# Weight slices laid out contiguous per partition in a two-layer encoder trunk on eight cores

### What does this kernel compute?

```python
for layer in range(DEPTH):
    hn = rmsnorm(h, norm_mix_g[layer])
    if layer % 2 == 0:
        mix = conv_pool_mixer(hn, cp_w_in[j], ..., cp_w_out[j])   # z = hn @ w_in; conv | pool; @ w_out
    else:
        mix = hgrn2_mixer(hn, hg_w_in[j], ..., hg_w_out[j])       # q, f, i, g = split(hn @ w_in); @ w_out
    h = h + mix
    h = h + swiglu_ffn(rmsnorm(h, norm_ffn_g[layer]), w1, w3, w2)  # (silu(h @ w1) * (h @ w3)) @ w2
return rmsnorm(h, final_g)
```

### Which lines change?

The host now stores every weight except `cp_pool_w` as slices of 128 output columns. In a slice, partition p holds its rows p, 128 + p, 256 + p, ... side by side, so that one partition's share of a slice is contiguous in HBM: 4 KB for a matrix with 1024 rows, 11 KB for `w2`. The pattern of the load changes with it. What lands in SBUF, the rings, the order and the waits are the same.

```diff
-    w_in0 = dram("cp_w_in", [D, 1536])
+    w_in0 = dram("cp_w_in", [12, 128, D])
...
-    w1 = dram("ffn_w1", [2, D, DFF])
-    w3 = dram("ffn_w3", [2, D, DFF])
-    w2 = dram("ffn_w2", [2, DFF, D])
+    w1 = dram("ffn_w1", [2, NJ, 128, D])
+    w3 = dram("ffn_w3", [2, NJ, 128, D])
+    w2 = dram("ffn_w2", [2, 8, 128, DFF])
...
-                pool.dma_start(out=out, in_=src.rearrange("(kc p) m -> p kc m", p=128)).then_inc(landed[i].h, landed[i].mark(*key, by=16))
+                pool.dma_start(out=out, in_=src.rearrange("p (kc m) -> p kc m", m=128)).then_inc(landed[i].h, landed[i].mark(*key, by=16))
...
-                    load(r22, w22, w22_in, w2[l][:, mo * 128:(mo + 1) * 128], (o_mm, m, "ffn", l, mo, 1), m, "w2", l, mo)
+                    load(r22, w22, w22_in, w2[l, mo], (o_mm, m, "ffn", l, mo, 1), m, "w2", l, mo)
...
+def _slices(w):
+
+    w = np.asarray(w, np.float32)
+    *lead, k, n = w.shape
+    w = w.reshape(*lead, k // 128, 128, n // 128, 128)
+    return np.ascontiguousarray(np.moveaxis(w, (-2, -3, -4), (-4, -3, -2))).reshape(*lead, n // 128, 128, k)
```

More of the change, by code:

```diff
@@ L86, in build @@
     inv_d = dram("invcnt", [128, NP * 4 * 16])
-    w_in0 = dram("cp_w_in", [D, 1536])
+    w_in0 = dram("cp_w_in", [12, 128, D])
     pool_w = dram("cp_pool_w", [4, 128, 128])
-    w_out0 = dram("cp_w_out", [D, D])
-    hg_in = dram("hg_w_in", [D, 4096])
-    hg_out = dram("hg_w_out", [D, D])
-    w1 = dram("ffn_w1", [2, D, DFF])
-    w3 = dram("ffn_w3", [2, D, DFF])
-    w2 = dram("ffn_w2", [2, DFF, D])
+    w_out0 = dram("cp_w_out", [8, 128, D])
+    hg_in = dram("hg_w_in", [32, 128, D])
+    hg_out = dram("hg_w_out", [8, 128, D])
+    w1 = dram("ffn_w1", [2, NJ, 128, D])
+    w3 = dram("ffn_w3", [2, NJ, 128, D])
+    w2 = dram("ffn_w2", [2, 8, 128, DFF])
     y = nc.dram_tensor("y", [NFULL * T, D], F32, kind="ExternalOutput").ap()
@@ L868, in w_ffn @@
                 for j in range(NJ):
-                    js = slice(j * 128, (j + 1) * 128)
-                    load(r8, w8, w8_in, w1[l][:, js], (f_mm, m, l, j, 1, "a"), m, "w1", l, j)
-                    load(r8, w8, w8_in, w3[l][:, js], (f_mm, m, l, j, 1, "b"), m, "w3", l, j)
+                    load(r8, w8, w8_in, w1[l, j], (f_mm, m, l, j, 1, "a"), m, "w1", l, j)
+                    load(r8, w8, w8_in, w3[l, j], (f_mm, m, l, j, 1, "b"), m, "w3", l, j)
                 for mo in range(8):
-                    load(r22, w22, w22_in, w2[l][:, mo * 128:(mo + 1) * 128], (o_mm, m, "ffn", l, mo, 1), m, "w2", l, mo)
+                    load(r22, w22, w22_in, w2[l, mo], (o_mm, m, "ffn", l, mo, 1), m, "w2", l, mo)
             def w_out(m, l, src):
                 for mo in range(8):
-                    load(r8, w8, w8_in, src[:, mo * 128:(mo + 1) * 128], (o_mm, m, "mix", l, mo, 1), m, "out", l, mo)
+                    load(r8, w8, w8_in, src[mo], (o_mm, m, "mix", l, mo, 1), m, "out", l, mo)
             for m in range(NP):
                 for j in range(4):
-                    load(r8, w8, w8_in, w_in0[:, 512 + j * 128:512 + (j + 1) * 128], (g_mm, m, "gate", j, 1), m, "gate", j)
-                    load(r8, w8, w8_in, w_in0[:, j * 128:(j + 1) * 128], (g_mm, m, "val", j, 1), m, "val", j)
+                    load(r8, w8, w8_in, w_in0[4 + j], (g_mm, m, "gate", j, 1), m, "gate", j)
+                    load(r8, w8, w8_in, w_in0[j], (g_mm, m, "val", j, 1), m, "val", j)
                 for j in range(4):
-                    load(r8, w8, w8_in, w_in0[:, 1024 + j * 128:1024 + (j + 1) * 128], (g_mm, m, "u", j, 1), m, "u", j)
+                    load(r8, w8, w8_in, w_in0[8 + j], (g_mm, m, "u", j, 1), m, "u", j)
                 for g in range(4):
@@ L889, in pool_program @@
                 for s, part, h in hg_order(m):
-                    c0 = {"q": 0, "f": 1024, "i": 2048, "g": 3072}[part] + h * 128
-                    load(r8, w8, w8_in, hg_in[:, c0:c0 + 128], (h_mm, m, s, part, h), m, s, part, h)
+                    c0 = {"q": 0, "f": 8, "i": 16, "g": 24}[part] + h
+                    load(r8, w8, w8_in, hg_in[c0], (h_mm, m, s, part, h), m, s, part, h)
                 if MODES[m] == "full":
@@ L985, in make_in_maps @@
         "par": par,
[L986 to L990, removed]
+        "cp_w_in": _slices(inp["cp_w_in"][0]), "cp_pool_w": np.ascontiguousarray(inp["cp_pool_w"][0]),
+        "cp_w_out": _slices(inp["cp_w_out"][0]), "hg_w_in": _slices(inp["hg_w_in"][0]),
+        "hg_w_out": _slices(inp["hg_w_out"][0]),
+        "ffn_w1": _slices(inp["ffn_w1"]), "ffn_w3": _slices(inp["ffn_w3"]),
+        "ffn_w2": _slices(inp["ffn_w2"]),
     }
```

### Where does the old version spend its time?

The page is one execution under the profiler, slowest core; times in us unless marked ns, Lnnn a source line. Parts: engine busy times, 40 slices in busy tenths (PEclk is TensorE's granted clock), DMA queues, the critical chain, the costliest instruction groups (busy, mean ns, idle before and its releaser), DMA issues.

```text
span 3497.5 us, 38822 instructions; the slowest of 8 cores (3455.9 to 3497.5 us)
## 1 busy us (share of the span) xinstructions
PE 2725.7 (78%) x14304; PEld 1323.3 (38%) x14304; DVE 1239.1 (35%) x1575; ACT 939.4 (27%) x1444; POOL 559.5 (16%) x625
## 2 busy tenths in 40 slices
PE   5769995587998648699975559986779986566997
PEld 3324443332443433234433334433324433432443
DVE  2641124454212445431135442112632124554112
ACT  3231123422211342221044432103231114443111
POOL 1012121001211200112121202110012112110210
PEclk8889997698999869899986769996989998677998
DMA  6057697215668741368783726673057679563864
GB/s 94 1 49 73 64 92 68 55 13 49 61 65 86 70 70 13 34 60 81 74 84 38 73 25 64 63 85 97 7 49 67 63 73 86 48 58 30 75 62 82
DMA packets 720422, 209.87 MB, mean 60 GB/s; under 512 B 713328, under 2 KB 713584, under 8 KB 720240
## 3 DMA queue, kind: packets, MB, share of 16 engines
q0 software_dynamic: 712320, 179.87, 55.2%
q1 hardware_dynamic: 7920, 27.50, 2.4%
HBM read 378.77 MB, written 8.39 MB: 111 GB/s over the span
## 4 chain that ended last, share of the span: by engine, by line
PE 64%; DVE 16%; ACT 9%; DMA 6%; issue 5%; DVEq 0%; ACTq 0%; SPq 0%; POOLq 0%
PE ps L278 55%; PE ps L362 4%; DVE hn L662 3%; DMA w<-ffn_w 3%; DMA xs<-xp 2%; DVE Cb L770 2%; DVE St L819 1%; PE ps L329 1%; DVE St L823 1%; PE ps L273 1%; DVE diag L685 1%; ACT sqr L502 1%; ACT FL L602 1%; ACT Sbf L626 1%; DVE tA L697 1%
## 5 line engine op out<-in xcount | busy, mean ns | idle before, releaser
L278 PE MATMUL ps<-hn,w 128*128 128x512 bf16 (+1 forms) x6400 | 1364.0, 375 | 36.4 <-DVE hn L662 36.4
L278 PEld LDWEIGHTS ps<-hn,w 128*128 128x128 bf16 x6400 | 606.9, 100 | 775.7 <-issue 104.6
L864 POOL DMA_DIRECT2D w<-ffn_w x312 | 295.2, 947 | 1413.9 <-PE ps L278 1409.3
L278 PE MATMUL ps<-h,w 128*128 128x512 bf16 x2112 | 471.0, 385 | 27.3 <-DMA w<-ffn_w 25.7
L678 DVE TENSOR_TENSOR h<-ps,tmp 128x512 bf16<-128x512 f32 x264 | 182.5, 691 | 725.8 <-PE ps L278 725.8
L524 ACT ACTIVATE tmp<-ps 128x512 f32<-128x512 f32 x264 | 157.7, 597 | 755.5 <-PE ps L278 755.4
L668 DVE TENSOR_TENSOR hT<-hT,ps 128x512 f32<-128x512 f32 x192 | 131.9, 687 | 569.7 <-PE ps L278 569.7
L502 ACT ACTIVATE sqr<-hT 128x512 bf16<-128x512 f32 x256 | 137.0, 615 | 684.9 <-DVE hT L668 673.3
L278 PEld LDWEIGHTS ps<-h,w 128*128 128x128 bf16 x2112 | 208.0, 99 | 289.3 <-issue 51.5
L864 POOL DMA_DIRECT2D w<-hg_w_in x192 | 169.4, 889 | 553.9 <-PE ps L278 553.1
L362 PE MATMUL ps<-a_bf,diag 128*128 128x512 bf16 x992 | 236.1, 398 | 28.2 <-DVE mu L743 28.2
(11 more groups left out here) (119 smaller groups left out, 1864.7 us busy)
## 6 DMA issues: line engine op xcount, KB each, us to landing
w<-ffn_w POOLq DMA_DIRECT2D x264, 256.0 KB, 5.2
w<-hg_w_in POOLq DMA_DIRECT2D x192, 256.0 KB, 6.9
w<-ffn_w POOLq DMA_DIRECT2D x48, 704.0 KB, 9.7
xs<-xp SPq DMA_DIRECT2D x36, 512.0 KB, 4.2
w<-cp_w_in POOLq DMA_DIRECT2D x48, 256.0 KB, 6.5
w<-cp_w_out POOLq DMA_DIRECT2D x32, 256.0 KB, 8.8
y<-yst SPq DMA_DIRECT2D x16, 512.0 KB, 2.6
w<-hg_w_out POOLq DMA_DIRECT2D x16, 256.0 KB, 5.5
```

The lines of the kernel that those rows point to most:

```text
L278: ins = pe.matmul(out, lhs(k), rhs(k), start=k == 0, stop=k == nk - 1)
L864: pool.dma_start(out=out, in_=src.rearrange("(kc p) m -> p kc m", p=128)).then_inc(landed[i].h, landed[i].mark(*key, by=16))
```

### What were the times without the change?

| what | before |
|---|---|
| time, median of 3 | 3494.91 us |
| profiled execution: time / span of the slowest core | 3499.02 / 3497.5 us |
| mean granted TensorE clock, that core | 0.864 |
| TensorE busy | 2725.7 us (78%) |
| VectorE / ScalarE / GpSimd busy | 1239.1 / 939.4 / 559.5 us |
| chain that ended last | PE 64%, DVE 16%, ACT 9%, DMA 6%, issue 5% |
| packets of the weights' queue | 712320, 179.87 MB, 55.2% of 16 engines' span |

### Faster or slower?

The kernel now needs 1.1% less time.

| what | before | after |
|---|---|---|
| time of the profiled execution | 3499.02 us | 3456.55 us |
| ratio of times, 95% interval | 1 | 0.9893 [0.985, 0.9935] |
| spans of the eight cores | 3455.9 to 3497.5 us | 3449.4 to 3455.0 us |
| mean granted clock, slowest core | 0.864 | 0.873 |

The plain medians over all timed runs, 3553.66 us before and 3738.19 us after, say nothing of the change, since in many runs of both kernels the cores of one die had a lower granted clock (0.76 and 0.79 against 0.87 in two of those after), so that every ratio and comparison here takes undisturbed runs alone.

The account below looks back on a forecast made before the run. The prediction took the kernel to be bound by TensorE, busy 78% of the span, where the change acts. From 3494.9 us it took 25.7 us of stalls and 7 us more, giving 3462 us, 3440 to 3488 eight times in ten.

Parts of the forecast that it names:

- The stall itself: In the down projections, TensorE's 25.7 us of standing still for late weight loads, in 13 waits, would go.
- The load's new time: The 704 KB load in the down projections would take 6 to 7 us, fitting under the 9.66 us of use.
- the term for the slower matmuls behind a stall: Down projection matmuls after the few long stalls would speed up, giving perhaps 5 to 8 us more.
- The activations' waits: TensorE's 63.6 us of waits for the activations hang on their own two buffers and stay, but for a few us.
- All other weight loads are ahead of their use: Outside the down projections' two-slot ring, no weight load was said to keep TensorE waiting.
- The freed queue time: Time freed on the DMA queues, beyond the late down-projection loads, was said to be off the path.
- The way to end slower: Badly spread long packets double the 704 KB load to about 19.4 us: about 3680 us; slower by over 2%: 0.03.

### Why the prediction came out as it did

The change made the kernel 1.1% faster: 3456.55 us in the profiled execution, 42.5 us less than before, at a ratio of 0.9893 [0.985, 0.9935]. The prediction was 3462 us in a range of 3440 to 3488, by the mechanism that the runs confirmed; one term of its sum was too small.

The main cause: the feed-forward layer's down projection reads `w2` through a ring of two slots, two buffers that the loads fill in turn, and a load was late by a hair. With short packets it took 9.7 us in the median on the slowest core, while TensorE used a slice up in 9.66 us. With long packets it takes 6.9 us and is in time. With `w2` put back alone the kernel took 3485.83 and 3489.12 us, no less than the kernel before beside it (3470.8 to 3487.69 us). With `w2` changed alone the ratio to the kernel before was 0.9943 [0.9923, 0.9963], and TensorE's waits for feed-forward weights on the slowest core fell to 0.2 us. In a second series the kernel with `w2` changed alone took 3462.61 us, the whole change 3456.27 us and the kernel before 3480.3 to 3525.74 us.

- **The stall itself was sized right.** The 25.7 us of waits were to go, and on that same core they went entirely.
- **The load's new time was sized right.** From the price of the activations' long packets, 20 GB/s per engine, the prediction took 200 ns for a packet of 4 KB read and 6 to 7 us for the 704 KB. Measured: 34.8% of 16 engines' 3455.0 us over 88704 packets, 217 ns, and 6.9 us.
- **The step that failed is the term for the slower matmuls behind a stall**, "perhaps 5 to 8 us more", of which with the activations' share 7 us went into the sum. It measured 13.8 us: the down projection's 2112 matmuls on the slowest core of before were busy 471.0 us before and 457.2 us after. The prediction read one stall, followed by 44 matmuls in 11.34 us instead of 9.66, and took it that only a few long stalls do that. The profile of before had nearly the whole sum: those matmuls took 385 ns in the mean, against 379 ns on core 1, which hardly waited, and 6 ns over 2112 of them is 12.7 us.
- **What the sum left out.** It gave that core 32.7 us. Its span fell by 46.0 us: 27.0 us of idle time, the 13.8 us, and 5.2 us spread over other work, whose cause stays open. The time fell by 42.5 us and not by 46.0, because another core is now the slowest.
- **The activations' waits stayed,** as forecast, and the "few us" that they were to give did not come: 63.6 us before and 63.9 us after on the same core. They hang on their own two buffers.
- **"All other weight loads are ahead of their use" was misread.** On the very core that the prediction read, TensorE waited 9.2 us in 8 waits for `cp_pool_w`, and on cores 0, 4, 5 and 6 it waited 0.9 to 4.1 us for layer 1's input weights. It cost the sum little: the layout of `cp_pool_w` was not changed and its waits stayed (7.0 to 9.8 us over the cores before, 7.8 to 13.7 us after), and the slowest core had no wait for the input weights.
- **The freed queue time was said to be off the path, and most of it is.** Of the 20.4 points of queue share that were saved, 16.7 were saved with `w2` left as it was, and that kernel was no faster than before. With `w2` alone changed, layer 1's input weights were late by 7.0 us on the slowest core, and that kernel was 6.3 us slower than the whole change, so some of the other loads' share may count once `w2` is in time.
- **The way to end slower,** a load of twice the time by badly spread packets, did not come about: 6.9 us.

That the length and number of the packets do it, and not the place in HBM, was shown by storing each slice in one block with its rows in their old order: 712320 packets, a load of 8.5 us, and a ratio of 0.9992 [0.9978, 1.0007]. How much of the shorter load is GpSimd's shorter issue (1.34 us before, 0.53 us after for a `w2` load) and how much the transfer itself was not measured apart. That the lateness costs, and not the short packets as such, was shown with a third slot for `w2` at the price of two slots of the other ring: a load of 10.8 us, no wait for it, its matmuls at 456.8 us in total. That kernel was no faster clear of noise (0.9983 [0.9964, 1.0002]), for the other ring's loads were then late, by 11.1 us on the slowest core; its three cores without such a wait ran 3440.6 to 3447.1 us, with all packets short.

The Trainium skill's page "DMA: Bandwidth & Descriptors" (Why small descriptors are slow) states a fixed cost of some 3 cycles per packet beside one for every 32 bytes, 27% for 256 bytes. By it, eight packets of 256 bytes made into one of 2 KB would fall from 88 to 67 cycles, to 0.76, an estimate from that page; the queue's share fell to 34.8 / 55.2 = 0.63, so the trace agrees in direction, and the gain was larger.

### What carries over to other kernels?

Look for the loads whose time to landing lies near the time in which their buffer is used up, and spend longer packets or another buffer there; in this kernel 16.7 of 20.4 points of saved queue share brought nothing by themselves, and beside the change to `w2` only some six of its forty us by the medians of a few runs. Price a late load as the stall and the slower clock behind it: here 25.7 us of stalls drew 13.8 us of slower matmuls. Where the slowest of several cores sets the time, read the waits of all cores before, since a change that evens out such waits is worth what the worst core loses (46.0 us) and not what the others do (2.7 us on core 1).

### What did the runs show of the hardware?

The cores of one program, with the same loads, were late by very different amounts: 3.2 us of waits on core 1, where a `w2` load took 8.1 us in the median, and 25.7 us on core 7, where it took 9.7 us, in one execution. Why the loads of some cores take longer stays open. The longer packets brought the eight spans from 41.6 us apart to 5.6 us.

GpSimd's issue of a feed-forward weight load took 873 ns in the median with short packets and 527 ns with long ones (1.34 and 0.53 us for a `w2` load), and GpSimd's busy time on the slowest core fell from 559.5 to 328.9 us.

The savings in queue share nearly added up: `w2`'s long packets alone took 3.5 points off the 55.2%, the others' alone 16.7, both together 20.4 (the sum is 20.2).
